# Filling TensorE's long waits with unread products of a constant matrix

## The diff under test

A new function issues a given number of products of the constant ones matrix with itself, 128x128, into a PSUM bank that nobody reads at that time. TensorE's list calls it, with fixed counts, ahead of waits at about twenty places. In one place a wait for a free bank is moved ahead of the products. No other engine's list changes.

```diff
         self.eng.wait_ge(self.sem, self.n)
+
+
+def keep_going(k, bank, count):
+
+    for _ in range(count):
+        k.nc.tensor.matmul(k.psum[:, bank, 0:P], k.ones[:], k.ones[:], start=True, stop=True)
...
             def _(pe):
+                keep_going(k, 5, 30)
                 wait_split(k, pe, first)
...
+                keep_going(k, 1, 12)
                 for v in range(len(index_units)):
                     index_score(v)
+                    if v >= 1 and index_units[v][1] == TT - 1:
+                        keep_going(k, 5, 4)
                 for t in range(n + DEEP):
...
-def head_norm_stage(k, name, groups, gain, squares, gain_scale=1.0):
+def head_norm_stage(k, name, groups, gain, squares, gain_scale=1.0, spare_steps=0):
...
             def _(pe):
+                keep_going(k, 4, spare_steps)
                 pe.wait_ge(scaled, TT * turn + TT)
...
                     mm.then_inc(turned, 1)
+                keep_going(k, 4, 6)
...
+                keep_going(k, 3, 9)
                 pe.wait_ge(at_vector, PICKS)
...
+                keep_going(k, 3, 34)
                 pe.wait_ge(at_vector, HOTS)
...
+                keep_going(k, 3, 30)
                 turn_x(0)
+                keep_going(k, 3, 7)
                 gate_up(0)
...
                 swap(n - 1)
+                keep_going(k, 7, 9)
...
+                keep_going(k, 7, 46)
                 for t in range(3):
...
                 sums(1)
+                keep_going(k, 5, 8)
                 pe.wait_ge(at_vector, 2)
                 spread_out(0, both_bank)
+                keep_going(k, 5, 6)
...
                 nc.tensor.matmul(k.psum[:, 7, 0:2], k.ones[:], lam_prod[:], start=True, stop=True).then_inc(lam_step, 1)
+                keep_going(k, 5, 10)
                 pe.wait_ge(lam_step, 3)
...
             nc.tensor.matmul(k.psum[:, 0], k.ones[:], sums[:], start=True, stop=True).then_inc(totalled, 1)
+            keep_going(k, 3, 33)
             for c in range(KC):
...
             pe.sem_inc(totalled, 1)
+            keep_going(k, 3, 21)
...
                 def turn(t):
-                    pe.wait_ge(ready, 2 * t + 2)
                     if t >= 3:
                         pe.wait_ge(copied, t - 2)
+                    if t == TT - 1:
+                        keep_going(k, 4 + t % 2, 26)
+                    pe.wait_ge(ready, 2 * t + 2)
                     for s in range(3):
...
             pe.wait_ge(k.gelu_done, 2 * BATCHES + 2)
+            keep_going(k, 0, 46)
             each_step(pe, step, 4 * SLOTS)
...
                         place_parts(joined)
-                        head_norm_stage(k, "out1_norm", 2, k.vecs[:, G_OUT:G_OUT + KC], k.squares[:])
+                        head_norm_stage(k, "out1_norm", 2, k.vecs[:, G_OUT:G_OUT + KC], k.squares[:], spare_steps=20)
                         out_projection_stage(k)
...
                 head_norm_stage(k, "out2_norm", DIFF_HEADS, k.vecs[:, SUBLN:SUBLN + 1].broadcast_to([P, KC]), k.squares2[:],
-                                1.0 - LAMBDA_INIT)
+                                1.0 - LAMBDA_INIT, spare_steps=32)
                 mix_query_stage(k, mix, tail, choice)
...
```

## The computation

```python
# block 1
h = rms_norm(x, g_mix) * (1 + scale_m) + shift_m
x = x + gate_m * hybrid_mixer(h, ...)          # two attention kinds, one with an indexed top-k
h = rms_norm(x, g_ffn) * (1 + scale_f) + shift_f
x = rms_norm(x + gate_f * hierarchical_moe(h, ...), g_final)
# block 2
h = modulate(rmsnorm(x, g_pre_mix), sh1, sc1)
q, k, v, z, gl = split_proj(h @ w_in)          # k and v of the context too
y = mix_branches(q, k_all, v_all, z, gl + b_gate, ...)   # differential attention and spatial gating
x_new = x + gt1 * rmsnorm(y, g_post_mix)
h2 = modulate(rmsnorm(x_new, g_pre_ffn), sh2, sc2)
x = x_new + gt2 * rmsnorm(peer(h2, ...), g_post_ffn)     # product keys choose 8 x 16 of 16384 experts per token
```

## Baseline

| What | Before |
|---|---|
| Time, median of 3 runs | 2942.36 us (2936.65 to 2943.78) |
| Span of the profiled execution | 2934.3 us |
| Mean granted TensorE clock | 0.938 |
| TensorE busy (PE) | 2683.3 us, 91% |
| TensorE weight loads (PEld) | 2185.1 us, 74% |
| VectorE busy (DVE) | 1841.2 us, 63% |
| ScalarE busy (ACT) | 1065.6 us, 36% |
| GpSimd busy (POOL) | 1033.2 us, 35% |
| DMA, mean rate | 220 GB/s |

### One profiled run, no edit

The page is one execution under the profiler, slowest core; times in us unless marked ns, Lnnn a source line. Parts: engine busy times, 40 slices in busy tenths (PEclk is TensorE's granted clock), DMA queues, the critical chain, the costliest instruction groups (busy, mean ns, idle before and its releaser), DMA issues. The chain is left out here.

```text
span 2934.3 us, 36529 instructions
## 1 busy us (share of the span) xinstructions
PE 2683.3 (91%) x13817; PEld 2185.1 (74%) x13821; DVE 1841.2 (63%) x3174; ACT 1065.6 (36%) x1682; POOL 1033.2 (35%) x494
## 2 busy tenths in 40 slices
PE   6897886889979998998987999999899979999999
PEld 3675775333348886877875899999899968888887
DVE  6958634011130535717955059998889967888888
ACT  2224542322332332116733323433455533333333
POOL 1222102222213344221123337887322233444442
PEclk8896778999969999998998999999999989999999
DMA  7830014899923434410042225877588899999995
GB/s 297 305 135 4 1 63 166 348 416 404 377 108 115 156 110 173 187 58 1 1 158 102 72 79 205 288 272 281 173 302 289 300 370 361 366 389 388 383 384 223
DMA packets 135610, 646.25 MB, mean 220 GB/s; under 512 B 21680, under 2 KB 22576, under 8 KB 91184
## 3 DMA queue, kind: packets, MB, share of 16 engines
q1 hardware_dynamic: 86512, 483.81, 43.8%
q0 software_dynamic: 48384, 158.38, 14.5%
q10 hardware_dynamic: 576, 2.27, 0.2%
HBM read 620.26 MB, written 75.50 MB: 237 GB/s over the span
## 5 line engine op out<-in xcount | busy, mean ns | idle before, releaser
L186 PE MATMUL psum<-h_hi,w_hi 128*128 128x384 f32 (+1 forms) x1808 | 673.3, 372 | 29.1 <-DVE h_lo L563 8.7
L188 PE MATMUL psum<-h_hi,w_lo 128*128 128x384 f32 (+1 forms) x1808 | 660.6, 365 | 0.0
L187 PE MATMUL psum<-h_lo,w_hi 128*128 128x384 f32 (+1 forms) x1808 | 660.2, 365 | 0.0
L167 POOL TENSOR_TENSOR w_lo<-ring,w_hi 128x2048 fp32r<-128x2048 f32 x64 | 302.8, 4732 | 758.0 <-ACT w_hi L160 717.9
L186 PEld LDWEIGHTS psum<-h_hi,w_hi 128*128 128x128 f32 x1808 | 347.8, 192 | 66.9 <-issue 24.4
L187 PEld LDWEIGHTS psum<-h_lo,w_hi 128*128 128x128 f32 x1808 | 347.8, 192 | 34.1 <-issue 1.7
L188 PEld LDWEIGHTS psum<-h_hi,w_lo 128*128 128x128 f32 x1808 | 346.4, 192 | 35.0
L2449 ACT ACTIVATE w_hi<-ring 128x2048 fp32r<-128x2048 f32 x127 | 242.5, 1909 | 219.8 <-PE psum L188 200.9
L186 PE MATMUL psum<-w_hi,a_hi 128*128 128x512 f32 x768 | 301.6, 393 | 19.5 <-DVE a_lo L2934 13.4
L187 PE MATMUL psum<-w_lo,a_hi 128*128 128x512 f32 x768 | 300.5, 391 | 0.0
L188 PE MATMUL psum<-w_hi,a_lo 128*128 128x512 f32 x768 | 300.4, 391 | 0.0
(11 more groups left out here) (483 smaller groups left out, 4647.3 us busy)
## 6 DMA issues: line engine op xcount, KB each, us to landing
ring<-in_weights SPq DMA_DIRECT2D x199, 1024.0 KB
w_expert_in<-in_experts_in SPq DMA_DIRECT2D x32, 2048.0 KB
hid_dram<-hid_acts SPq DMA_DIRECT2D x64, 384.0 KB
gates_dram<-block_gates SPq DMA_DIRECT2D x24, 1024.0 KB
hid_tiles<-hid_dram SPq DMA_DIRECT2D x64, 384.0 KB, 6.3
gate_tiles<-gates_dram SPq DMA_DIRECT2D x15, 1536.0 KB, 12.0
o<-in_ada_later SPq DMA_DIRECT2D x16, 1024.0 KB, 6.1
w_expert_down<-in_experts_down SPq DMA_DIRECT2D x16, 1024.0 KB
```

What stands on the lines that cost most here:

```text
L167: k.nc.gpsimd.tensor_tensor(lo, slot(k, n), hi.bitcast(F32), ALU.subtract).then_inc(k.w_ready, 1)
L186: k.nc.tensor.matmul(out, hi, x_hi, start=start, stop=False)
L187: k.nc.tensor.matmul(out, hi, x_lo, start=False, stop=False)
L188: return k.nc.tensor.matmul(out, lo, x_hi, start=False, stop=stop)
```

## On the chip

Change in run time: -0.35%.

The changed kernel takes 2930.04 us against 2942.15 before (medians of 7 runs each), a ratio of 0.9965 with an interval of 0.9953 to 0.9977: 12 us less, where 28 were forecast.

What follows compares the result with a forecast made beforehand. The prediction took TensorE, busy 91% of the span and slow behind long waits, to bound most of the kernel. Its terms summed to about 28 us off 2942.15, giving 2914 us, 8 times in 10 between 2896 and 2934.

Steps and rivals of the forecast that it cites:

- The turns of the two head norms may halve, 2.8 us each: Head norms: the 32 turns, which took 6.27 and 6.09 us, may halve, 2.8 us gained in each norm.
- the sums of squares give 2.5: Sums of squares behind the 9.62 us wait, which took 9.82 us: about 2.5 us gained.
- the merge gives 4: Feed-forward merge around 860, at clock 0.50: 4 us gained, partly hidden behind ScalarE and VectorE.
- the forecast's step: Turns halve, 2.8 us each, sums give 2.5, merge up to 4; without their products 8 to 11 us slower.
- Mostly they end before the awaited data come, with little margin: At the waits: thirty added products take 8 to 9 us of 8.75, 46 about 12 of 12.6 and 13.4.
- The start gives 2 us: Start stage, first projection behind the 8.75 us wait for h_lo: about ten slow products no longer slow, about 2 us.
- Two us each for the projections behind the norms and the query products: Projection behind each head norm, and query products behind the sums of squares: 2 us gained at each.
- The expert stage, at a DMA share near 1, nothing: Expert stage, where the DMA share is near 1: no gain.
- index scores and routing: Index scores and routing: 2 us gained together.
- Choice, differential attention and tail, 2 each: Expert choice, differential attention's start and the tail: about 2 us gained at each.

## Looking back

### Why the gain was 12 us and not 28

The forecast was right in direction and in what gains: products behind a wait run at half speed at first (0.42 us each, 0.23 later), and products of a constant in the wait take that away at the projections. It was wrong in what hangs on it.

- **The turns of the two head norms may halve, 2.8 us each; the sums of squares give 2.5; the merge gives 4: this is the step that failed.** It took TensorE's duration in a stretch for the stretch's price. Together these were 12.1 us of the 28. Measured on VectorE's instructions around them they gave 0.9: the first norm 1.04 (12.89 to 11.85 us), the second 0.7 (12.73 to 12.03), the sums of squares 0.17 (19.37 to 19.20), and the merge became 1.05 longer. So these stretches make up 11 us of the 16 that are missing.

  The main cause is that VectorE, not TensorE, set most of the time in the norms and around the sums of squares; they gave 1.9 of 8.1 us. The norms' eight copies on VectorE take 0.67 us each and were the limit as soon as TensorE was a little faster: with an extra product of 0.23 us behind every group of four turns, 1.8 us in each norm, the norms still took 11.87 and 12.05 us. Around the sums of squares VectorE was idle for only 3.10 of the 19.37 us before the change. With the products ahead of them taken out the stretch was 19.15 us; with 1.8 us of extra products in it 20.07, so TensorE does hold a part of it.

  In the merge the clock was not raised: it was 0.50 from 860 to 870 us, as before the change. It was not held in the sums of squares either, with 0.50 again from 1586 to 1588. What the merge would give at the full clock was not tested.

  As a whole, the kernel without the products ahead of the two norms' turns, the merge's turns and the sums of squares took 2931.29 us, a ratio of 0.9976 (0.9961 to 0.9990): 3 to 6 us less gain, where the forecast's step asks for 8 to 11. One end stays open: the kernel with the extra products took 2933.14 us against 2927.11 for the changed one measured beside it, 6 us more, and the three stretches account for 0.9 of that.
- **"Mostly they end before the awaited data come, with little margin": wrong at five places, but of small weight.** The wait begins before TensorE has entered the stage that holds the products, by 5.36 us at the start and 4.95 in the merge. So they began late, and slow, and outlasted the data by 3.5 us at the start, 4.4 and 1.1 in the merge, 0.5 and 0.7 in the norms. With fewer of them at these places the kernel took 2925.73 us, a ratio to the kernel before of 0.9954 against 0.9965 and 0.9954 for the full change: no difference that can be measured.
- **The start gives 2 us: it gave nothing.** With twice the products at the start TensorE's first projection product stood 11.3 us behind the kernel before, and by 120 us none of it was left: VectorE is busy 32.2 of the 35 us from 85 to 120 and sets that part.
- **Two us each for the projections behind the norms and the query products: right in kind, and near in size.** TensorE's lead, that is how much earlier it starts the same product than in the kernel before, grew by 1.6 us, 1.6 us and 2.5 us over their first products (the last by 1.2 in a second trace). At the two norms it grew by the same 1.6 us with the six products behind the turns alone, without those ahead of them. The merge's projection and one behind 1250 us, which the forecast did not list, gave 2.7 and 1.6.
- **"The expert stage, at a DMA share near 1, nothing": it held, but the forecast still counted what stands ahead of it.** TensorE led by 3 to 6 us in the first expert products of the six traces whose kernel has products of ones in the routing, and left the stage 1.5 to 6.1 us behind the kernel before; without any products in the first block it went in 0.5 us behind and came out 4.4 behind. Inside the stage TensorE waited 19.9 to 23.6 us for transfers of the experts' weights in the six, 18.7 in the one without and 15.3 in the kernel before: nearly all of the lead went into longer waits. So the terms ahead of this stage (2 at the start, 4.8 for the first norm and its projection, 2 for index scores and routing) could reach the end only in small part, as far as these traces show. Why the one trace of the kernel before is shorter here than all others (311.6 us against 315.4 to 319.2 from the first product to the last copy) stays open.
- **Choice, differential attention and tail, 2 each:** over their first products the lead grew by 1.6 and 0.6 us, and from 2360 to 2442 us, at the tail's added products, by -0.9 to 3.6 us in seven traces, so what the tail's are worth is not settled. From 2135 to 2360 us, where nothing was added, all seven lost 1.4 to 6 us on the one trace of the kernel before; that stays open too.

With only the second block's later products left in, the kernel kept 7 us of the gain (0.9975, 0.9960 to 0.9989). Behind most of these waits dense products follow directly.

The Trainium skill, "TensorE: Matmul & The Clock Gate", section "What's actually happening", says that the slow start is the default and that activity lifts it. The first projection agrees: its products followed one another every 0.42 us behind the wait before the change, and every 0.23 us behind the added products. The same section of the Trainium skill puts the penalty of such a ramp under 1% of a typical kernel's span. No run here measures the whole penalty: the change won 0.35% (0.23 to 0.47), and 0.46% (0.26 to 0.66) in a second measurement, while the mean granted clock rose from 0.938 to 0.959 and not to 1.

### What to carry to other kernels

Keeping TensorE's clock up paid here only where dense products follow the wait and set what comes next; where turns or sums hand over to VectorE piece by piece, compare its time per piece (0.67 and 1.27 us here) with TensorE's before any gain is counted. A lead that runs into a stage that waits for transfers turns into longer waits there. Before counts are fixed, look at when the engine can begin (its entry into the stage), not when its wait begins, and at the clock that it will begin with. A change of a third of a per cent needs its gain read off stretches between fixed instructions of several traces, since the lead along one trace also holds several us that change from one execution to the next.

### What the runs showed of the hardware that was not expected

- The time of a fixed number of products in a wait is not fixed: the same 32 took 7.38 and 8.91 us in two executions of the changed kernel, and 10.22 in one of the kernel without the first block's and the merge's products. In their first 4 us the granted clock was 1.00, 0.60 and 0.50. The Trainium skill, "TensorE: Matmul & The Clock Gate", section "What's actually happening", says of the number of slow products at a start that it varies from run to run; the two executions of the changed kernel agree.
- A busy TensorE is not always given the full clock. In the merge it was recorded as busy all of 10 us at a granted clock of 0.50, in part with products of the ones matrix and in part with sums of two columns each, whose 32 records took 6.99 us.
- The lower clock follows the same short wait in some executions and not in others: behind a wait of 1.9 us near 1220 us the clock fell to 0.50 in the trace of the kernel before and in the changed kernel's second trace, and stayed at 1.00 in its first.
